# Channel-major inputs, sb keys as the first stage, memory stages moved behind the DeltaNet ones, in a hybrid decoder layer on 8 cores

## The chip, the cores and the metric

One Trainium2 chip. The same program runs on 8 cores; core c computes 64 of the 512 tokens and nothing passes between the cores. Times are device microseconds of the slowest core. A kernel's time is the median of its runs.

## The reference, cut to what matters

One layer, width 1024, 512 tokens, 256 memory tokens, 4 heads of 128, fp32.

```python
h = rms_norm(x, norm1_g)
[gdn q|k|v, z, a, b, sb q|k|v, mem q, gates] = h @ w_in
A: gated DeltaNet: causal conv (4 taps) + silu on q/k/v, l2norm of q/k, decay, chunked recurrence; out * silu(z)
B: stick-breaking attention with rms-normed sq, sk over the causal keys
C: softmax attention of rms-normed mem q into km, vm = rms_norm(mem, mem_norm_g) @ w_mem_kv
x = x + (sum_i sigmoid(gate_i) * (branch_i @ w_br_i)) @ w_o
x = x + square(relu(rms_norm(x, norm2_g) @ w_up)) @ w_down
```

## The kernel before, in words

**Stages.** All weights are streamed from HBM once, in units of 128 x 2048 fp32 (1 MB), in the order in which `Plan` lists the stages. A *context stage* (`context_stage`, for keys and values that every token needs) is cut in halves of 1024 weight columns. Each half is split into a high part (ScalarE, `high_part`, L969) and a low part (GpSimd, `low_part`, L551), both fp32r, kept in three buffers (`SPLIT`); a product takes three fp32r matmuls, high x high, high x low, low x high (`product`, L568 to L570). A half of `sbk`, `gdnk`, `gdnv` or `sbv` has 4 pieces (one for each bank) of 6 matmuls, a half of `memk` or `memv` has 2 such pieces. An *own stage* (`own_stage`, L643) multiplies a whole unit with the core's 64 tokens in plain fp32: `q`, `gate_mem`, `z`, `gate_sb`, `gate_gdn`, the branch products, `wo`, `up`, `down`. Order before: memk, memv, ab, gdnk, gdnv, gdnq, sbk, sbv, q, gate_mem, z, gate_sb, ... with the pieces of q and gate_mem woven between the halves of gdnk, gdnv and gdnq (`weave`).

**The activations.** The token rows of mem (2 tiles) and of x (4 tiles) are loaded as they are; step `norm_T` transposes a tile on TensorE (8 transposes, L670), VectorE multiplies by the gain (L1279), ScalarE makes the high part (L1033), VectorE (L1288) or GpSimd (L561) the low part, into memT and hT. ScalarE sums the squares (L1027). The row factor of the norm is applied to the results (`norm_rows`: one matmul L678 broadcasts it over partitions, and VectorE multiplies each gdnk and gdnv bank by it at L1202).

**Order of the work.** `make_timeline` writes one list of steps by hand; every engine walks through it and does its part of each step, in order. `dense` steps are the weight pieces. Behind the front come the DeltaNet steps: for each of 4 token tiles `gdn_gram` and `gdn_beta` (VectorE L1426 to L1442), then `solve_rows` and `solve` (VectorE L1466 and L1467, 15 rows one after the other), then inverse, u/w and the state recurrence. Between those steps stand pieces and attention steps of the list `FILLER`, as many before each step as `FILLED` says.

**Steps around the change.** `conv_taps` (VectorE, L1327, three taps for each channel tile), `silu` (VectorE L1338 after ScalarE's tanh L1058), `k_sums` (L703) and `sbk_sums` (L725), each 32 matmuls of one column, `decay_logits` and `decay_sums`, `k_norms`, `q_scale`, `memk_norms` and `memk_T` (norm and transpose of the memory keys). A norm factor is `rsqrt`, 12 small VectorE operations in a chain (L1185 to L1191).

**Queues and slots.** All loads are issued by SyncE in one fixed order; a load waits until its slot is free. Up to the end of `sbv` only three slots of 1 MB (`ring`) exist, then the seven of `late_ring` (they lie on hT and the split buffers), and after `sb_out` five more (`mixers`).

## Time and profile before

| | |
|---|---|
| median of 3 runs | 395.25 us |
| runs | 395.25, 391.1, 396.38 us |
| the profiled execution | 391.1 us, its slowest core's span 389.3 us |
| spans of the 8 cores | 382.3 to 389.3 us |
| mean granted TensorE clock | 0.969 to 0.991 |
| TensorE busy | 345.2 us (89%) |
| VectorE, ScalarE, GpSimd busy | 179.9, 110.4, 65.1 us |
| HBM read | 82.33 MB |

The profile describes the slowest core of one execution; the span is from its first to its last instruction, and 1.8 us of the execution's time lie outside it. Busy shares are averages over stages with different limits, so the stretches below are read one by one. A matmul of fp32 operands stands as two records, one of fp32r operands as one.

### The profile page before, as it was taken

How to read it: one execution, taken by the hardware profiler on the slowest of the kernel's cores; microseconds unless marked ns; L12 is line 12 of the kernel's file. 1: busy time of each engine (PE TensorE's matmuls, PEld its weight loads, DVE VectorE, ACT ScalarE, POOL GpSimd, SP SyncE). 2: the span in 40 equal slices, each digit the busy share in tenths (PEclk: the TensorE clock that was granted, in tenths of full speed). 3: DMA queues.
4: the chain of work that ended last, by engine and by line, in shares of the span. 5: the costliest groups of instructions: out<-in, count | busy, mean ns of one | idle time of the engine just before them, and what ended most of it. 6: DMA issues, size and time to landing. Idle time of an engine off the chain costs nothing.

```text
span 389.3 us, 4527 instructions; the slowest of 8 cores (382.3 to 389.3 us)
## 1 busy us (share of the span) xinstructions
PE 345.2 (89%) x1796; PEld 223.8 (57%) x1796; DVE 179.9 (46%) x373; ACT 110.4 (28%) x177; POOL 65.1 (17%) x33
## 2 busy tenths in 40 slices
PE   1696788999999999889999999999997799999754
PEld 1485545666568278777879679577673233333210
DVE  0658993008743937876752665453435211010100
ACT  2356760513523044453031222721221101010100
POOL 1356861422340013405000000000000000000000
PEclk9999996999998799999998999999999999999999
DMA  7993362168356365022009995651799999999993
GB/s 207 318 302 94 108 223 103 51 204 285 132 205 204 108 210 223 6 102 102 8 25 308 316 341 202 196 174 62 212 321 337 343 334 346 342 338 346 322 324 134
DMA packets 12581, 82.89 MB, mean 213 GB/s; under 512 B 1552, under 2 KB 1680, under 8 KB 3216
## 3 DMA queue, kind: packets, MB, share of 16 engines
q1 hardware_dynamic: 12560, 82.60, 64.1%
q8 instruction: 14, 0.23, 0.3%
q14 instruction: 7, 0.06, 0.1%
HBM read 82.33 MB, written 0.26 MB: 212 GB/s over the span
## 4 chain that ended last, share of the span: by engine, by line
PE 68%; DVE 12%; DMA 11%; POOL 3%; issue 3%; ACT 3%; SPq 0%; DVEq 0%; ACTq 0%
PE dense L643 17%; DMA mixers<-in_stream 9%; PE dense L568 7%; PE mixer L652 7%; PE dense L569 7%; PE dense L570 7%; PE mixer L643 4%; DMA small<-in_params 2%; PE dense L615 2%; POOL w_lo L551 2%; PE mixer L904 2%; PE mixer L887 2%; PE mixer L824 2%; PE mixer L650 2%; DVE slab_G L1441 1%
## 5 line engine op out<-in xcount | busy, mean ns | idle before, releaser
L551 POOL TENSOR_TENSOR w_lo<-ring,w_hi 128x1024 fp32r<-128x1024 f32 x24 | 59.0, 2466 | 112.2 <-ACT w_hi L969 112.2
L568 PE MATMUL dense<-hT,w_hi 128*128 128x512 f32 x96 | 40.4, 421 | 0.0
L569 PE MATMUL dense<-hT,w_hi 128*128 128x512 f32 x96 | 38.3, 399 | 0.0
L570 PE MATMUL dense<-hT,w_lo 128*128 128x512 f32 x96 | 38.2, 398 | 0.0
L643 PE MATMUL dense<-late_ring,slab_G 128*64 128x512 f32 x136 | 31.2, 597 | 5.3 <-DMA late_ring<-in_stream 5.3
L969 ACT ACTIVATE w_hi<-ring 128x1024 fp32r<-128x1024 f32 (+1 forms) x25 | 25.6, 1024 | 31.6 <-PE dense L570 19.2
L652 PE MATMUL mixer<-slab_G 128*128 128x128 f32 x192 | 27.6, 295 | 2.3 <-DVE slab_G L1495 2.3
L652 PEld LDWEIGHTS mixer<-slab_G 128*128 128x128 f32 x192 | 24.6, 203 | 7.2 <-issue 4.3
L643 PE MATMUL dense<-mixers,slab_G 128*64 128x512 f32 x104 | 23.6, 597 | 2.6 <-DMA mixers<-in_stream 2.3
L568 PEld LDWEIGHTS dense<-hT,w_hi 128*128 128x128 f32 x96 | 18.6, 194 | 9.1 <-issue 5.4
L643 PEld LDWEIGHTS dense<-late_ring,slab_G 128*64 128x64 f32 x136 | 9.1, 136 | 24.7 <-issue 15.3
L569 PEld LDWEIGHTS dense<-hT,w_hi 128*128 128x128 f32 x96 | 18.5, 193 | 4.0 <-issue 0.5
L570 PEld LDWEIGHTS dense<-hT,w_lo 128*128 128x128 f32 x96 | 18.5, 192 | 4.1
L568 PE MATMUL dense<-w_hi,memT 128*128 128x512 f32 x32 | 14.2, 445 | 6.9 <-POOL w_lo L551 5.2
L1327 DVE SCALAR_TENSOR_TENSOR conv_kv<-mixers,small,conv_kv 128x511 f32<-128x511 f32 (+2 forms) x24 | 19.6, 838 | 0.7 <-DVE mixers L1202 0.2
L643 PE MATMUL mixer<-ring,h_own 128*64 128x512 f32 x64 | 17.2, 663 | 0.7 <-DVE small L1321 0.7
L670 PE MATMUL mixer<-const,slab_G 128*128 128x128 f32 x48 | 8.1, 324 | 10.6 <-DMA slab_G<-in_mem 10.6
L643 PEld LDWEIGHTS dense<-mixers,slab_G 128*64 128x64 f32 x104 | 7.5, 136 | 17.2 <-issue 12.2
L1202 DVE TENSOR_TENSOR mixers<-dense,norm_rows 128x512 f32<-128x512 f32 x8 | 5.5, 692 | 19.8 <-PE dense L570 19.8
L1533 DVE COPY slab_G<-mixer 128x256 f32<-128x256 f32 x4 | 1.7, 425 | 26.7 <-PE mixer L941 26.7
L643 PE MATMUL dense<-late_ring,h_own 128*64 128x512 f32 x56 | 13.7, 604 | 0.0
L670 PEld LDWEIGHTS mixer<-const,slab_G 128*128 128x128 f32 x48 | 7.0, 171 | 11.7 <-issue 8.8
(265 smaller groups left out, 565.5 us busy)
## 6 DMA issues: line engine op xcount, KB each, us to landing
ring<-in_stream SPq DMA_DIRECT2D x33, 1024.0 KB, 7.4
late_ring<-in_stream SPq DMA_DIRECT2D x27, 1024.0 KB, 13.2
mixers<-in_stream SPq DMA_DIRECT2D x13, 1024.0 KB, 17.1
slab_G<-in_x SPq DMA_DIRECT2D x4, 512.0 KB, 12.7
ring<-in_stream SPq DMA_DIRECT2D x3, 512.0 KB, 5.8
slab_G<-in_mem SPq DMA_DIRECT2D x2, 512.0 KB, 7.8
const<-in_consts SPq DMA_DIRECT2D x1, 680.0 KB, 17.1
x_own<-in_x SPq DMA_DIRECT2D x2, 128.0 KB, 18.8
```

The lines of the kernel that those rows point to most:

```text
L551: pool.tensor_tensor(low, raw, high.bitcast(F32), ALU.subtract).then_inc(S["low"], 1)
L568: pe.matmul(dst, lhs[0], rhs[0], start=first, stop=False)
L569: pe.matmul(dst, lhs[0], rhs[1], start=False, stop=False)
L570: return pe.matmul(dst, lhs[1], rhs[0], start=False, stop=last)
L615: ins = pe.matmul(bank[0:QIN, :], h_own[:, kt, :], unit_ap(p["units"][kt // kts], kts)[:, kt % kts, :], start=kt == 0, stop=kt == KT - 1)
L643: ins = pe.matmul(bank[half_rows(half), 0:n], a, w[:, k, half * n:(half + 1) * n], start=first, stop=last)
L650: ins = pe.transpose(dst[:, h, :], lhs[:, h, :], ident)
L652: ins = pe.matmul(dst[:, h, :], lhs[:, h, :], rhs[:, h, :], start=True, stop=True)
L670: ins = pe.transpose(pah[2 * (n % 2) + half][:, k, :], norm_source(n)[:, half, k * P:(k + 1) * P], ident)
L824: ins = pe.matmul(pa[n % 4][:, r * 256:(r + 1) * 256], spread[row // 4][:, row % 4, :], blocks, start=True, stop=True)
L969: act.activation(high, raw, ACT.Copy).then_inc(S["high"], 1)
L1327: ins = dve.scalar_tensor_tensor(out=y[:, tap:], in0=copy[:, 0:SEQ - tap], scalar=conv_c[:, CONV - 1 - tap, H + c:H + c + 1], in1=y[:, tap ...
```

## The change

x and mem are also given channel-major by the host (in_x_T, in_mem_T: channel on the partition), so hT and memT are made from them without TensorE: for x ScalarE makes the high part with the gain, VectorE the low part (`split_x`); for mem VectorE makes both (`split_mem`). The token rows are still loaded, for the sums of squares. The stages stand in the order sbk, gdnk, ab, gdnv, gdnq, memk, then memv with gate_mem woven in, then sbv; q is woven into gdnv. The first half of sbk is loaded and split in two parts of 512 columns, and its matmuls are ordered part by part (`first_half`). sbk_sums and sbk_norms stand behind the first half of gdnk, memk_norms and memk_T directly before the first gdn_gram. FILLER loses sbk, sbk_sums and sbk_norms and gains memv and gate_mem.

```diff
+        self.context_stage("sbk", 512, H, 0)
+        self.context_stage("gdnk", 512, H, 0)
+        self.context_stage("ab", P, 1, 0)
+        self.context_stage("gdnv", 512, H, 0)
+        self.own_stage("gdnq", 4, KT, 0, whole=True)
         self.context_stage("memk", 512, MT, 0)
         self.context_stage("memv", 512, MT, MT)
...
+        self.own_stage("gate_mem", 2, KT, 0)
         self.context_stage("sbv", 512, TT, 0)
...
-        self.weave(["gdnk", "gdnv", "gdnq"], ["q", "gate_mem"], 2)
+        self.weave(["gdnv", "gdnq"], ["q"], 0)
+        self.weave(["memv"], ["gate_mem"], 0)
...
-FILLER = ["sbk"] * 16 + ["sbv"] * 16 + [
-    "z", "own_gram", "sbk_sums", "z", "q_sums", "sbk_norms", "q_norms", "gate_sb", "mem_scores", "gate_sb",
+FILLER = ["gate_mem", "memv", "memv"] * 4 + ["sbv"] * 16 + [
+    "z", "own_gram", "z", "q_sums", "q_norms", "gate_sb", "mem_scores", "gate_sb",
...
 FILLED = [
-    0, 5, 1, 0, 0, 3, 2, 2, 2, 1, 3,
-    3, 0, 9, 1, 1, 1, 1, 0, 1,
-    0, 1, 2, 1, 0, 1, 3, 1, 0, 0, 0, 0,
+    0, 6, 2, 0, 0, 4, 3, 2, 2, 1, 2,
+    2, 0, 3, 1, 1, 1, 0, 0, 1,
+    0, 1, 1, 1, 0, 1, 3, 1, 0, 0, 0, 0,
...
+    for k in range(4):
+        step("split_x", k)
+    for half in range(KT // 2):
+        dense(H)
+        if half < KT // 2 - 2:
+            step("split_x", 2 * half + 4)
+            step("split_x", 2 * half + 5)
+        elif half == KT // 2 - 2:
+            step("own_gains")
+    dense(H)
+    step("norm_squares", MT, N)
+    step("sbk_sums")
+    dense(H)
     step("norm", MT, N)
...
+    dense(H)
     step("norm_rows")
+    step("sbk_norms")
     dense_to("gdnk")
     for j in range(H):
         step("conv_taps", j)
+    dense_to("ab")
+    step("norm_squares", 0, MT)
+    dense(3)
+    step("decay_logits")
+    step("norm", 0, MT)
+    for k in range(KT):
+        step("split_mem", k)
     step("silu", 0)
+    dense(5)
+    step("decay_sums")
+    step("k_squares")
     dense_to("gdnv", 2)
     step("q_scale")
+    step("k_sums")
     dense_to("gdnv")
+    step("k_norms")
     step("q_T")
...
     step("q_rows_T")
+    dense_to("memk")
+    step("memk_norms")
+    for m in range(MT):
+        step("memk_T", m)
...
+            sp.dma_start(small[:, 0:n_par], params).then_inc(S["params_landed"], 16)
+            load_x_T(0)
+            load_part(slice(0, HALF // 2), S["first_part_landed"])
+            load_x_T(1)
+            load_part(slice(HALF // 2, HALF), S["first_half_landed"])
+            load_x_T(2)
+            load_part(slice(HALF, UNIT), landed[0])
+            load_x_T(3)
+            load(1)
+            load_x_T(4)
+            load(2)
+            sp.dma_start(const[:, :], consts[:, :]).then_inc(S["consts_landed"], 16)
+            for n in range(MT, N_NORM, 2):
+                load_norm(n)
+            sp.wait_ge(S["low_first"], 1)
+            load(3)
+            load(4)
+            sp.dma_start(raw_memT, mem_T.rearrange("p (k m) -> p k m", m=N_MEM)).then_inc(S["mem_T_landed"], 16)
...
                     if t == 0:
                         pe.wait_ge(S["q_T_ready"], 2)
+                        pe.wait_ge(S["head_ready"], MT)
...
+                elif what == "split_x":
+                    k = i[0]
+                    act.wait_ge(x_T_landed[[0, 1, 2, 2, 3, 3, 4, 4][k]], 16)
+                    act.activation(hT[:, 0, k, :], raw_xT[:, k, :], ACT.Copy, scale=g1[:, k:k + 1]).then_inc(S["x_hi"], 1)
...
+                elif what == "split_mem":
+                    k = i[0]
+                    dve.wait_ge(S["mem_T_landed"], 16)
+                    high, gain = memT[:, 0, k, :], gm[:, k:k + 1]
+                    link(dve.tensor_scalar(high, raw_memT[:, k, :], gain, None, ALU.mult))
+                    dve.scalar_tensor_tensor(out=memT[:, 1, k, :], in0=raw_memT[:, k, :], scalar=gain, in1=high.bitcast(F32),
+                                             op0=ALU.mult, op1=ALU.subtract).then_inc(S["mem_ready"], 1)
+                elif what == "split_x":
+                    k = i[0]
+                    dve.wait_ge(S["x_hi"], k + 1)
+                    dve.scalar_tensor_tensor(out=hT[:, 1, k, :], in0=raw_xT[:, k, :], scalar=g1[:, k:k + 1],
+                                             in1=hT[:, 0, k, :].bitcast(F32), op0=ALU.mult, op1=ALU.subtract)\
+                       .then_inc(S["x_ready"], 1)
```

## Rows read from the trace of the kernel before

**Rows 1.** Busy time of each engine by stretch; columns: us, PE, PEld, DVE, ACT, POOL, clock, DMA.

```profile
0.00:16.00 16.00, 3.91 (x16) 3.14 (x16) 4.23 (x8) 4.56 (x5) 4.91 (x6) 1.00 0.83 249
16.00:33.00 17.00, 16.82 (x77) 13.67 (x78) 10.60 (x23) 7.82 (x13) 6.63 (x4) 1.00 0.94 278
33.00:45.00 12.00, 6.78 (x30) 4.82 (x29) 11.23 (x13) 10.99 (x18) 11.75 (x7) 1.00 0.26 76
45.00:61.00 16.00, 12.55 (x55) 8.25 (x56) 14.11 (x27) 7.70 (x12) 9.57 (x5) 0.94 0.63 220
61.00:75.00 14.00, 13.45 (x52) 10.22 (x50) 2.13 (x9) 5.60 (x12) 2.38 (x1) 0.82 0.01 2
```

**Rows 2.** The same view around three falls of the clock.

```profile
60.10:65.80 5.70, 5.69 (x12) 3.80 (x12) 0.72 (x1) 0.60 (x1) 0.00 (x0) 0.50 0.17 72
...
209.40:213.70 4.30, 4.30 (x26) 4.18 (x25) 1.38 (x2) 0.00 (x0) 0.00 (x0) 0.62 0.98 290
```

**Rows 3.** Chain of waits: start us, us, what; the end of the kernel.

```profile
343.39 5.96 PE dense L643 x27
349.35 33.84 DMA mixers<-in_stream
383.24 1.96 PE dense L643 x8
```

**Rows 4.** Timeline of SyncE: the loads into the last five slots.

```profile
273.12 4.06 SPq L506 DMA_DIRECT2D mixers<-in_stream  x5
```

**Rows 5.** Group by line on the page: the transposes of the norm.

```profile
L670 PE MATMUL mixer<-const,slab_G 128*128 128x128 f32 x48 | 8.1, 324 | 10.6 <-DMA slab_G<-in_mem 10.6
```

**Rows 6.** Timeline: the first split on ScalarE, two context matmuls on TensorE.

```profile
7.03 1.06 ACT L969 ACTIVATE w_hi<-ring 128x1024 fp32r<-128x1024 f32 x1 [5.01 <-DMA ring<-in_stream]
71.21 0.39 PE L568 MATMUL dense<-hT,w_hi 128*128 128x512 f32 x1
71.44 0.39 PE L569 MATMUL dense<-hT,w_hi 128*128 128x512 f32 x1
```

**Rows 7.** Chain of waits: an own piece, sbk_sums and what follows it.

```profile
82.81 1.87 PE mixer L643 x8
...
205.78 3.55 PE dense L725 x32
209.33 4.41 PE mixer L652 x24
```

**Rows 8.** Timeline of VectorE, front: taps of both parts, silu, one norm factor's first operations.

```profile
91.27 11.17 DVE L1327 SCALAR_TENSOR_TENSOR conv_kv<-mixers,small,conv_kv 128x511 f32<-128x511 f32 x12 [0.16 <-DVE mixers L1202]
104.42 2.42 DVE L1338 SCALAR_TENSOR_TENSOR conv_kv<-mixers,conv_kv 128x2048 f32<-128x2048 f32 x1 [1.99 <-ACT mixers L1058]
107.48 1.70 DVE L1185 TENSOR_SCALAR small<-small 128x4 f32<-128x4 f32 x1
111.41 0.69 DVE L1375 TENSOR_TENSOR mixers<-mixers,small 128x512 f32<-128x512 f32 x1
128.17 9.01 DVE L1327 SCALAR_TENSOR_TENSOR conv_kv<-mixers,small,conv_kv 128x511 f32<-128x511 f32 x12
```

**Rows 9.** Timeline: VectorE's decay step beside ScalarE's, and an operation of 256 columns.

```profile
71.44 0.18 DVE L1313 SCALAR_TENSOR_TENSOR small<-small 128x16 f32<-128x16 f32 x1 [3.68 <-ACT small L1049]
156.73 0.43 DVE L1363 SCALAR_TENSOR_TENSOR q_y<-mixers,q_y 128x256 f32<-128x256 f32 x1 [0.49 <-ACT mixers L1080]
```

**Rows 10.** Timeline of VectorE: first gram step and the end of the solve.

```profile
139.47 1.13 DVE L1426 TENSOR_SCALAR slab_G<-mixer,small 128x128 f32<-128x128 f32 x4 [1.76 <-PE mixer L797]
147.71 0.69 DVE L1436 TENSOR_TENSOR slab_G<-slab_G,mixer 128x512 f32<-128x512 f32 x1 [5.20 <-PE mixer L805]
197.61 0.69 DVE L1481 TENSOR_TENSOR slab_G<-slab_G,const 128x512 f32<-128x512 f32 x1
```

**Rows 11.** Timeline: a low part on GpSimd, and a VectorE operation beside another.

```profile
93.01 2.84 POOL L551 TENSOR_TENSOR w_lo<-ring,w_hi 128x1024 fp32r<-128x1024 f32 x1 [6.59 <-ACT w_hi L969]
...
162.62 2.03 DVE L1441 TENSOR_TENSOR slab_G<-slab_G,const 128x512 f32<-128x512 f32 x1
```

More of the change, by code:

```diff
@@ L77, in weave @@
             order.append(p)
-            if p["stage"] == stages[-1]:
+            if p["stage"] == stages[-1] and p["last"]:
                 order += moved
@@ L227, in make_timeline @@
     step("q_rows_T")
+    dense_to("memk")
+    step("memk_norms")
+    for m in range(MT):
+        step("memk_T", m)
     filler = []
-    pieces = {name: iter(plan.pieces_of(name)) for name in ("sbk", "sbv", "z", "gate_sb", "gate_gdn", "br_sb")}
+    pieces = {name: iter(plan.pieces_of(name)) for name in ("memv", "gate_mem", "sbv", "z", "gate_sb", "gate_gdn", "br_sb")}
     for name in FILLER:
@@ L529, in _ @@
                   .then_inc(S["x_own_landed"], 16)
[L530 removed]
+            for u in range(5, len(UNITS)):
                 load(u)
@@ L551, in low_part @@
                 pool.tensor_tensor(low, raw, high.bitcast(F32), ALU.subtract).then_inc(S["low"], 1)
-            for n in range(SPLIT - 1):
+            part = slice(HALF // 2, HALF)
+            pool.wait_ge(S["high"], 1)
+            pool.tensor_tensor(w_lo[:, 0, part], slot_ap[0][:, part], w_hi[:, 0, part].bitcast(F32), ALU.subtract)\
+                .then_inc(S["low"], 1)
+            for n in range(1, SPLIT - 1):
                 low_part(n)
@@ L570, in product, with first_half @@
                 return pe.matmul(dst, lhs[1], rhs[0], start=False, stop=last)
+            def first_half():
+                for k in range(2):
+                    x_high, x_low = hT[:, 0, k, :], hT[:, 1, k, :]
+                    w_high, w_low = (w[:, 0, k * 512:(k + 1) * 512] for w in (w_hi, w_lo))
+                    for part, (w, a) in enumerate([(w_high, x_high), (w_high, x_low), (w_low, x_high)]):
+                        if part == 0:
+                            pe.wait_ge(S["high" if k else "high_first"], 1)
+                            pe.wait_ge(S["x_hi"], k + 1)
+                        elif part == 1:
+                            pe.wait_ge(S["x_ready"], k + 1)
+                        else:
+                            pe.wait_ge(S["low" if k else "low_first"], 1)
+                        for j in range(H):
+                            ins = pe.matmul(banks[j][:, :], w[:, j * P:(j + 1) * P], a, start=k + part == 0, stop=False)
+                            if k == 1 and part == 2:
+                                ins.then_inc(S["piece_done"], 1)
             def context_piece(p):
```

228 lines of the change are left out of this document (78 added, 150 removed).

## The prediction

> **What bounds the kernel now.** I read the page's shares first, then the end of the chain of waits, then the stretches, then the timeline of each engine up to 216 us. The end is a transfer: from 349.35 the chain holds one load wait of 33.84 us, and only 8 matmul records and one VectorE operation follow it [rows 3]. That does not make the kernel a transfer problem as a whole. The loads that run without a gap to the end begin when the last five slots open, at 273.12 [rows 4], and they can't begin before TensorE has used up enough earlier units, which it does in the order of the list of steps. So the end moves with the moment at which TensorE reaches that place, one for one. What decides that moment is the front and the DeltaNet part, where TensorE has little idle time but not none: of the first 16 us it is busy 3.9, in 33 to 45 it is busy 6.8 of 12, in 45 to 61 it is busy 12.6 of 16, and from there on it is almost full [rows 1]. Idle up to 75 us: 12.1 + 0.2 + 5.2 + 3.4 + 0.6 = 21.5 us. Later two other things bound it: VectorE's chain of gram steps and the solve, which ends at 198.3 [rows 10], beside TensorE's pieces, and the clock, which stands at 0.50 (1.2 GHz) for 5.7 us after an idle of 3.4 us and at 0.62 for 4.3 us after the one-column matmuls of sbk_sums [rows 2].
>
> **The prices.** A context matmul takes 0.227 us from start to start [rows 6], so a half of 24 takes 5.45 us and a stage of four such halves 21.8 us; memv (48 matmuls) 10.9 us; an own piece 1.87 us; sbk_sums 3.6 us [rows 7]; the 48 transposes 8.1 us [rows 5]. Three taps on four channel tiles take VectorE 9.0 us alone and 11.2 us with one low part of GpSimd beside them [rows 8, 11]. A norm factor is 12 small operations, 3.9 us in one case (from 107.48 to 111.41) of which 1.5 are a wait of the first: 2.4 us without it [rows 8].
>
> **Part 1: from the start to the first gram step, now at 139.0** (TensorE's transposes end with VectorE's L1426 at 139.47 [rows 10]).
> - Work on TensorE: sbk comes in (+21.8), memv goes behind (-10.9), gate_mem's four pieces too (-7.5), the transposes go (-8.1), sbk_sums comes in (+3.6). Sum -1.1 us. The row loads that stay feed only ScalarE's sums; the two new loads (2 MB of x, 1 MB of mem) fall where loads have room, as the DMA share of 0.26, 0.63 and 0.01 in the stretches from 33 to 75 shows [rows 1], so I price them at nothing; if that cover is gone, 3 MB at the 278 GB/s of a stretch with share 0.94 are 11 us.
> - Clock: the stretch at 0.50 behind norm_rows goes, since its idle goes (half of 5.7, -2.9); the slow stretch behind sbk_sums comes in (0.38 of 4.3, +1.6). Sum -1.3 us.
> - Idle that goes: -21.5 us.
> - Idle that comes. (a) Start: the first split now stands at 7.03 with 0.58 MB loaded ahead of it [rows 6]; parameters, one tile of x and one part of weights are 0.57 MB, so again 7.0, then two splits of 512 columns: first matmul at 7.8. In the later halves of sbk VectorE's low parts of x compete with GpSimd's of the weights: 1.2 more (0 to 2.7). 9.0 us. (b) decay_sums: from the end of gdnk TensorE has ab (16 matmuls, 3.7), a piece of q and two of gdnv (4.6), the small logits step (0.3), and four of gdnv with a piece of q (7.3), in all 15.9 us; VectorE has the last evacuation 1.1, taps 11.2, logits 0.7, then ScalarE 3.7 [rows 9], then 0.4: 17.1, or 19.3 with a second low part beside the taps. 1.2 to 3.4, I take 2.5. (c) k_sums: TensorE reaches it 10.5 us later (a piece of q and six of gdnv, and decay_sums); VectorE has 0.4, the memory norm 2.4, split_mem 16 operations of 256 columns (0.43 for one of that size [rows 9], 0.2 for the cheaper of the pair at the least; about 6), silu 2.4, and ScalarE the squares 1.9: 13.1 us and 2.2 more for each low part that runs beside. 0.9 to 7.1, I take 4.0, nearer to the row without such a wait. (d) Handovers of q_T, gdnq and the first memk piece, whose banks are emptied just before: 1.7 (0.7 to 3). (e) memk_norms: nothing is queued on TensorE between the last memk piece and memk_T. Evacuation 1.35, sum 0.65, norm factor 2.4, scaling 0.7, transposes and copy 1.1: 6.2 us (5.3 to 8.6). Before, memv covered this. Sum of (a) to (e): 23.4 us (15.8 to 32.6).
> - First gram step: 139.0 - 1.1 - 1.3 - 21.5 + 23.4 = 138.5.
>
> The front gives back nearly all that it gains: its removed idle is large, but VectorE gets split_mem and the key taps just ahead of what TensorE waits for.
>
> **Part 2: to the end of the solve, now 59.3 us long.** VectorE waits 5.20 us for the beta transposes of the first tile [rows 10], which stand on TensorE behind five context pieces (6.8 us). There are six pieces there now, two of them gate_mem: 9.2 us, +2.4. TensorE has just been idle for 6 us and so runs at 1.2 GHz: from rows 2 up to +2.9, I take +2.4. The fourth gate_mem unit is loaded into a slot that comes free only when the last half of memv is split: 0 to 3, I take +1.5. The inverse no longer waits for the nine pieces that cover the solve: -0.7. Sum +5.6. TensorE's smaller filling (3 pieces, not 9, in the solve) costs nothing in itself, as VectorE's chain is the bound; it leaves TensorE idle for some 7 us.
>
> **Part 3: behind the solve.** sbk_sums is gone from a stretch where TensorE is the bound: -3.6, and its slow clock -1.6. The idle in the solve brings a slow stretch of its own: +2.9 (0 to 2.9). Sum -2.3. From z on the steps stand as before, and the transfers that bound the end follow.
>
> **Sum:** -0.5 + 5.6 - 2.3 = +2.8 us, against the profiled execution's 391.1 (span 389.3 and 1.8 around it): 393.9. That execution is the fastest of the three and 4.15 us under their median; I put the difference on the median: 395.25 + 2.8 = 398.0 us.
>
> **A rule weighed.** The taps took 2.2 us more where one low part of 2.84 us ran beside them, and a VectorE operation with both operands in SBUF took 2.03 us beside a low part against 0.69 for the same size [rows 8, 10, 11]; in the stretch from gdnk to k_sums I count one such meeting in (b) and at most one in (c). The Trainium skill (SBUF — State Buffer, SBUF: two separate sides) states it as an exclusive lock, which whoever starts first (GpSimd, or a VectorE operation with two SBUF inputs) keeps for its whole instruction, while the other stands still. By that rule no meeting in the stretch is free, and the time goes towards rival 2; with the meetings that I count it stays 398.0.
>
> **The rivals.**
> 1. *Faster: the stalls stay at their lower ends.* 15.8 us of new idle instead of 23.4 (-7.6), no load wait and half the clock cost in part 2 (-2.7), half of it in part 3 (-1.4): 398.0 - 11.7 = 386.3. For it: 5.2 us of VectorE's wait at the first gram step, and the removed idle and transposes are certain. Against it: stall (e) has no cover at all. 0.22.
> 2. *Slower: VectorE stands still while GpSimd makes low parts.* Each meeting costs about 2.2 us [rows 8, 11]. Four or five low parts fall between the end of gdnk and k_sums, where VectorE is now late. It decides from the point where VectorE's list there (13.1 us) is longer than TensorE's 10.5, which it is. Stalls at their upper ends (+9.2) and one more low part in the gram chain (+1.5): 398.0 + 10.7 = 408.7. 0.22.
> 3. *Nothing moves: the transfers bound the end anyway.* The last 33.84 us are a load wait [rows 3]. If the stream were bound from much earlier, a shift in front would be swallowed: 395.3. Against it: the issues at 273.12 waited for TensorE's side. 0.08.
> The forecast's own case has 0.48.
>
> **How the numbers follow.** A measurement of this kernel can tell about 2% from no change: 387.3 to 403.2. Faster: most of rival 1 and a little of the forecast's, 0.21. Slower: rival 2 and the upper end of the forecast's case (its own range is 389 to 406), 0.26. Within: 0.53. Range 385 to 408, which takes in most of both rivals.
>
> **What would show it.** First matmul near 7.8 us; sbk ends near 32; a wait of 1 to 3 us at decay_sums and of about 4 at k_sums; an idle of about 6 us before memk_T, with the clock at 0.5 behind it; the first gram step near 138.5; TensorE idle for 7 us in the solve; from there to the end the same length as before less 2. The prediction is wrong if the first gram step is before 132 or after 146, or if the end does not follow it.

## The result and the profile after

The kernel after takes 412.31 us (median of 12 runs, 410.5 to 417.9) against 393.9 us (median of 13, 391.1 to 396.5) for the kernel before: a ratio of 1.0465, interval 1.0423 to 1.0508. It is slower, and 4.3 us above the upper end of the range.

In many runs one or more pairs of neighbouring cores run at a lower granted clock (mostly 0.87 to 0.92) and need 8 to 40 us more, so kernels are compared below by the median span of the cores whose mean clock is 0.925 or more. Less the same median of the kernel before I call this the *distance*. For the kernel after it is +21.5 us (406.1 against 384.6), but this 384.6 comes from the session of the first experiments; from the session of the 12 runs only the profiled execution of the kernel before has a list of its cores (median 387.0, so +19.1). The profiled executions stand 21.3 us apart by their slowest cores, the medians of the runs 18.4.

Stretches of the kernel after (core 4, the slowest), columns as in [rows 1]; the first five answer to it.

```profile
0.00:16.00 16.00, 7.97 (x24) 5.65 (x24) 4.32 (x8) 6.12 (x8) 3.54 (x6) 1.00 0.84 204
16.00:33.00 17.00, 12.15 (x42) 9.50 (x43) 9.19 (x5) 5.40 (x7) 8.24 (x4) 0.80 1.00 339
33.00:45.00 12.00, 12.00 (x55) 9.91 (x54) 0.00 (x0) 9.22 (x15) 4.80 (x2) 1.00 0.98 304
45.00:61.00 16.00, 16.00 (x82) 13.77 (x81) 4.94 (x14) 2.48 (x6) 2.67 (x2) 0.89 0.41 137
61.00:75.00 14.00, 12.33 (x53) 6.97 (x51) 10.54 (x23) 6.37 (x9) 3.29 (x2) 1.00 0.07 30
90.00:105.00 15.00, 13.82 (x48) 9.57 (x48) 12.87 (x33) 3.91 (x5) 2.39 (x1) 0.79 0.41 141
105.00:121.00 16.00, 15.33 (x62) 11.47 (x63) 4.07 (x9) 3.59 (x5) 4.75 (x2) 0.68 0.20 66
```

Idle time from 33 to 61 is gone, as forecast. But from 16 to 33, where TensorE had only 0.2 us of idle time in [rows 1], it now stands 4.85 us (17.00 less 12.15), and four of the seven stretches have a clock of 0.68 to 0.89. The DMA share from 16 to 45 is 1.00 and 0.98, so the loads have used up the room that they had there.

The most useful view is the same one cut at three events: the first gram step, the transpose of the finished inverse, the end. First the kernel before (core 0), then after (core 4).

```profile
0.00:138.84 138.84, 117.16 (x491) 78.27 (x492) 77.85 (x141) 54.69 (x79) 50.34 (x27) 0.95 0.55 178
138.84:198.99 60.15, 57.10 (x286) 47.44 (x285) 43.75 (x100) 22.93 (x41) 14.72 (x6) 1.00 0.30 105
198.99:389.30 190.31, 170.94 (x1025) 98.13 (x1023) 58.34 (x133) 32.80 (x58) 0.00 (x0) 0.99 0.82 272
```

```profile
0.00:153.82 153.82, 123.27 (x491) 87.89 (x491) 85.77 (x159) 56.91 (x86) 44.13 (x23) 0.89 0.53 175
153.82:222.97 69.15, 58.10 (x267) 42.13 (x267) 39.72 (x99) 19.58 (x31) 14.26 (x6) 0.92 0.32 107
222.97:410.60 187.63, 167.49 (x992) 94.08 (x992) 56.63 (x120) 32.19 (x57) 0.00 (x0) 0.99 0.82 276
```

The *front*, up to the first gram step, is 15.0 us longer: TensorE's idle time went from 21.7 to 30.6 us, and its busy time from 117.2 to 123.3, though by the forecast it has 1.1 us less work, as the granted clock fell from 0.95 to 0.89. (Busy time times clock is 111.3 and 109.7 us: 1.6 less, so the work did shrink.) The *gram phase*, from there to the inverse, is 9.0 us longer (idle 3.1 to 11.1). The rest is 2.7 us shorter. The medians of all eight cores say the same: first gram step at 136.8 and 151.4 us, gram phase 60.1 and 69.3.

The waits of the front, from the timeline of the kernel after: TensorE at sbk's third half, ahead of it ScalarE, GpSimd and VectorE; then TensorE at ab, at decay_sums, at k_sums, and at memk_T, behind v's taps. Between them stands a small VectorE operation that met a low part.

```profile
6.37 0.75 DVE L1304 SCALAR_TENSOR_TENSOR hT<-mixers,small,hT 128x512 fp32r<-128x512 f32 x1 [2.98 <-ACT hT L1051]
6.90 3.78 PE L599 MATMUL dense<-hT,w_hi 128*128 128x512 f32 x8 [6.90 <-ACT w_hi L981]
19.66 1.06 ACT L989 ACTIVATE w_hi<-ring 128x1024 fp32r<-128x1024 f32 x1 [5.78 <-DMA ring<-in_stream]
20.80 2.38 POOL L565 TENSOR_TENSOR w_lo<-ring,w_hi 128x1024 fp32r<-128x1024 f32 x1 [4.48 <-ACT w_hi L989]
21.37 2.36 DVE L1304 SCALAR_TENSOR_TENSOR hT<-mixers,small,hT 128x512 fp32r<-128x512 f32 x1 [7.29 <-ACT hT L1051]
26.63 0.77 PE L581 MATMUL dense<-hT,w_hi 128*128 128x512 f32 x1 [4.47 <-DVE hT L1304]
...
69.60 3.83 PE L618 MATMUL dense<-hT,w_hi 128*16 128x512 f32 x16 [1.67 <-DVE mixers L1224]
90.20 0.61 PE L714 MATMUL mixer<-small,const 128*128 128x16 f32 x2 [3.78 <-DVE small L1338]
92.73 2.23 DVE L1213 SCALAR_TENSOR_TENSOR small<-small 128x2 f32<-128x2 f32 x1
105.67 6.21 PE L721 MATMUL mixer<-const,mixers 128*128 128x1 f32 x32 [1.64 <-ACT mixers L1092]
129.17 17.40 DVE L1351 SCALAR_TENSOR_TENSOR conv_kv<-mixers,small,conv_kv 128x511 f32<-128x511 f32 x12
132.15 2.40 POOL L565 TENSOR_TENSOR w_lo<-ring,w_hi 128x1024 fp32r<-128x1024 f32 x1 [12.11 <-ACT w_hi L989]
150.98 1.97 PE L677 MATMUL mixer<-const,mixers 128*128 128x128 f32 x8 [8.00 <-DVE mixers L1323]
```

The low part of x takes VectorE 0.75 us alone and 2.36 us where GpSimd had begun first: it ends 0.55 us behind GpSimd. The operation of two columns at 92.73 takes 2.23 us where its like beside no low part take 0.16. The taps take 17.40 us where the same twelve took 9.01 [rows 8]; four low parts (one is shown) of 2.4 us lie within them, 9.6 us in all, and VectorE lost 8.4. The memk norms are queued behind them.

Clock behind these waits (windows of the kernel after; the last line is the kernel before, core 0, behind its own k_sums):

```profile
26.60:30.00 3.40, 3.37 (x8) 2.72 (x9) 3.40 (x3) 0.00 (x0) 2.12 (x1) 0.50 0.98 328
92.00:95.50 3.50, 3.50 (x10) 2.65 (x9) 3.18 (x6) 0.62 (x3) 2.39 (x1) 0.50 0.00 0
105.00:106.00 1.00, 0.33 (x3) 0.34 (x4) 0.00 (x0) 1.00 (x2) 0.00 (x0) 1.00 0.00 0
105.00:112.00 7.00, 6.33 (x34) 6.32 (x36) 0.00 (x0) 1.56 (x2) 2.35 (x1) 0.61 0.00 0
112.00:116.00 4.00, 4.00 (x9) 1.08 (x8) 0.00 (x0) 0.46 (x1) 0.00 (x0) 0.50 0.00 0
153.82:158.00 4.18, 4.18 (x16) 3.02 (x18) 2.26 (x8) 1.64 (x3) 0.18 (x1) 0.53 0.00 0
...
124.00:126.00 2.00, 2.00 (x10) 1.37 (x11) 0.77 (x5) 0.00 (x0) 0.00 (x0) 0.50 0.04 8
```

So not one slow stretch of 5.7 us as in [rows 2], but one behind each of the waits of 4.47, 3.78 and 8.00 us (5, 6 and 7 us long, the last reaching into the gram phase), and one of 10 us that begins inside k_sums at about 106.5, 1 us after its start at full clock. Behind the wait of 1.67 us at 69.60 the clock stayed at 1.00. A fall inside k_sums is not new: core 0 of the kernel before has one of 7 us from 124 on, with no wait ahead of it, and its core 4 has none.

The gram phase: VectorE at the first beta, ScalarE's high part and the tanh of silu queued behind it, TensorE at the fourth gate_mem unit and at the end of the solve.

```profile
167.48 0.69 DVE L1460 TENSOR_TENSOR slab_G<-slab_G,mixer 128x512 f32<-128x512 f32 x1 [9.51 <-PE mixer L822]
170.50 1.06 ACT L989 ACTIVATE w_hi<-ring 128x1024 fp32r<-128x1024 f32 x1 [7.29 <-DMA ring<-in_stream]
171.47 1.89 ACT L1080 ACTIVATE mixers<-conv_kv 128x2048 f32<-128x2048 f32 x1
174.35 1.56 PE L670 MATMUL dense<-ring,h_own 128*64 128x512 f32 x4 [2.11 <-DMA ring<-in_stream]
...
222.97 1.12 PE L677 MATMUL mixer<-const,slab_G 128*128 128x128 f32 x4 [7.30 <-DVE slab_G L1505]
```

The wait of 9.51 us answers to the 5.20 of [rows 10]. TensorE ran at 0.53 of its clock from 153.82 to 158.00, which is part of it. The end has the form of [rows 3, 4], later by 20.3 us at the issue; first the chain of waits, then SyncE's timeline:

```profile
369.02 35.47 DMA mixers<-in_stream
404.53 1.96 PE dense L670 x8
```

```profile
293.43 3.80 SPq L506 DMA_DIRECT2D mixers<-in_stream  x5
```

### The profile page after: what moved, and what is told of

Same layout as the page of the kernel before. It is cut to its first block, busy times and chain, and to the rows that moved or that the text cites. A ratio compares the mean times of both kernels' runs of the same rounds, so it can differ in the third digit from the quotient of the medians.

```text
span 410.6 us, 4420 instructions; the slowest of 8 cores (403.2 to 410.6 us)
## 1 busy us (share of the span) xinstructions
PE 348.9 (85%) x1748; PEld 224.1 (55%) x1748; DVE 182.1 (44%) x377; ACT 108.7 (26%) x174; POOL 58.4 (14%) x29
## 4 chain that ended last, share of the span: by engine, by line
PE 53%; DVE 24%; DMA 14%; ACT 3%; issue 3%; SPq 1%; POOL 1%; DVEq 0%; ACTq 0%
PE dense L670 17%; DMA mixers<-in_stream 9%; DVE conv_kv L1351 7%; PE mixer L679 7%; DMA ring<-in_stream 6%; PE dense L581 4%; PE dense L582 4%; PE dense L583 4%; PE mixer L677 2%; PE mixer L921 2%; PE mixer L904 2%; PE mixer L841 2%; PE mixer L721 2%; DVE mixers L1224 1%; DVE small L1213 1%
## 5 line engine op out<-in xcount | busy, mean ns | idle before, releaser
L565 POOL TENSOR_TENSOR w_lo<-ring,w_hi 128x1024 fp32r<-128x1024 f32 x23 | 56.6, 2463 | 115.8 <-ACT w_hi L989 115.8
L581 PE MATMUL dense<-hT,w_hi 128*128 128x512 f32 x88 | 38.6, 438 | 5.9 <-DVE hT L1304 4.5
L582 PE MATMUL dense<-hT,w_hi 128*128 128x512 f32 x88 | 37.0, 420 | 0.0
L583 PE MATMUL dense<-hT,w_lo 128*128 128x512 f32 x88 | 36.6, 416 | 0.0
L1351 DVE SCALAR_TENSOR_TENSOR conv_kv<-mixers,small,conv_kv 128x511 f32<-128x511 f32 (+2 forms) x24 | 30.0, 1270 | 0.7 <-DVE mixers L1224 0.2
L679 PE MATMUL mixer<-slab_G 128*128 128x128 f32 x192 | 26.1, 283 | 2.3 <-DVE slab_G L1519 2.3
L679 PEld LDWEIGHTS mixer<-slab_G 128*128 128x128 f32 x192 | 23.0, 191 | 7.3 <-issue 4.3
L581 PEld LDWEIGHTS dense<-hT,w_hi 128*128 128x128 f32 x88 | 18.3, 208 | 14.9 <-POOL w_lo L565 6.7
L670 PE MATMUL dense<-mixers,slab_G 128*64 128x512 f32 x104 | 23.6, 597 | 3.1 <-DMA mixers<-in_stream 2.8
L583 PEld LDWEIGHTS dense<-hT,w_lo 128*128 128x128 f32 x88 | 18.1, 206 | 4.2
L1304 DVE SCALAR_TENSOR_TENSOR hT<-mixers,small,hT 128x512 fp32r<-128x512 f32 x8 | 11.9, 1536 | 14.0 <-ACT hT L1051 14.0
L670 PE MATMUL dense<-ring,h_own 128*64 128x512 f32 (+1 forms) x72 | 15.6, 564 | 2.1 <-DMA ring<-in_stream 2.1
L581 PE MATMUL dense<-w_hi,hT 128*128 128x512 f32 x32 | 13.8, 432 | 0.0
L582 PE MATMUL dense<-w_lo,hT 128*128 128x512 f32 x32 | 12.9, 405 | 0.0
```

Source lines behind the costliest of these rows:

```text
L565: pool.tensor_tensor(low, raw, high.bitcast(F32), ALU.subtract).then_inc(S["low"], 1)
L581: pe.matmul(dst, lhs[0], rhs[0], start=first, stop=False)
L582: pe.matmul(dst, lhs[0], rhs[1], start=False, stop=False)
L583: return pe.matmul(dst, lhs[1], rhs[0], start=False, stop=last)
L670: ins = pe.matmul(bank[half_rows(half), 0:n], a, w[:, k, half * n:(half + 1) * n], start=first, stop=last)
L679: ins = pe.matmul(dst[:, h, :], lhs[:, h, :], rhs[:, h, :], start=True, stop=True)
```

## The experiments

Theory O: the order leaves waits without cover, and each brings a stretch at the lower clock. Theory L (rival 2): GpSimd's low parts hold VectorE. Theory I, for the run on inputs alone: making the parts of x and mem on VectorE, beside GpSimd's low parts, is what costs. The table has the spans and the distance, each with the kernel before in its own session (but for the first row, as said above), and, from the profiled execution, the first gram step (median of all eight cores) and the length of the gram phase (median of the cores at a clock of 0.925 or more), all in us. The kernel before has 136.8 and 60.1 there.

| kernel | spans here / before | distance | first gram step | gram phase |
|---|---|---|---|---|
| after; again in another session | 406.1 / 384.6; 407.0 / 388.2 | +21.5; +18.8 | 151.4; 152.5 | 69.3; 68.9 |
| before without low parts | 371.4 / 384.6 | -13.2 | 124.8 | 57.8 |
| after without low parts | 386.3 / 384.6 | +1.7 | 135.9 | 66.2 |
| x split early | 401.4 / 384.6 | +16.8 | 146.5 | 68.1 |
| v's taps late | 405.2 / 388.9 | +16.3 | 150.3 | 69.8 |
| v's taps late, filler moved | 399.3 / 384.6 | +14.7 | 149.1 | 69.5 |
| sbk norms and mem split late | 396.4 / 385.4 | +11.0 | 142.2 | 68.7 |
| first half whole | 404.4 / 385.4 | +19.0 | 151.4 | 68.8 |
| old order, new inputs | 387.0 / 385.4 | +1.6 | 137.0 | 60.1 |
| four repairs; again | 388.4 / 385.4; 391.8 / 388.9 | +3.0; +2.9 | 134.4; 137.1 | 67.9; 67.2 |
| after, gate_mem early | 406.4 / 387.0 | +19.4 | 157.4 | 64.1 |
| four repairs, gate_mem early | 391.6 / 387.0 | +4.6 | 145.5 | 60.3 |
| the same, memv ahead of memk_T | 393.7 / 387.0 | +6.7 | 148.9 | 58.3 |
| four repairs, five pieces ahead of memk_T; again | 386.1 / 388.9; 387.9 / 388.2 | -2.8; -0.3 | 138.9; 138.9 | 58.0; 58.0 |
| four repairs without low parts | 379.7 / 388.9 | -9.2 | 131.2 | 62.0 |

The distance of the kernel after is taken as 20.2, the middle of the two. It moved through its base, and so in part does every other: 384.6 and 388.9 both come from chip 2, less than an hour apart, and in the sessions with 387.0, 388.9 and 388.2 a fifth to two fifths of the counted cores of the kernel before ran at 0.925 to 0.95. Its cores at 0.96 or more have medians of 384.6, 385.4, 386.1, 386.4 and 386.9 in the five sessions. So a distance across sessions is good to about 2.5 us only.

**Low parts left out, in after and in before.** From the fourth half on GpSimd makes 32 of 1024 columns; the rest of the low weights is stale, so that part of the products is left out.

```diff
+                elif n >= SPLIT:
+                    raw, high, low = raw[:, 0:32], high[:, 0:32], low[:, 0:32]
```

> The changed kernel, in which GpSimd subtracts only 32 of 1024 columns of a low part from the fourth half on (the rest of the low buffers keeps old values, so this part of the computation is left out). Theory L (VectorE stands still while GpSimd makes low parts, and the new order makes it wait where it is late): the taps of v fall from 17.4 to about 9 us, those of k from 13.2 to 9, and the kernel is 15 us or more faster than the changed one, near 395. Theory O (the order of the steps leaves TensorE without cover, whoever is late): the taps shorten but the idle before memk_T and behind the first gram step stays, and no more than 6 us are gained (over 405).

> The same omission in the kernel before. Theory L: GpSimd's low parts stand beside less VectorE work there, so the gain is small, 5 us at most (388 or more). Theory O says nothing here. If this one gains as much as the changed kernel does, the lock is not what the change brought.

After gained 17 to 20 us, before 13.2. Without low parts the two still stand 14.9 us apart (386.3, from six cores, and 371.4, same session), so of the difference only 4 to 7 us go with them. The taps of v fell as theory L said, from the 17.40 us above to 9.02:

```profile
112.43 9.02 DVE L1353 SCALAR_TENSOR_TENSOR conv_kv<-mixers,small,conv_kv 128x511 f32<-128x511 f32 x12
```

Theory L alone falls, as a size: it gave the kernel before 5 us at most. Theory O missed too, as it gave the kernel after 6 us at most. The omission also takes away TensorE's own waits for low parts, in the front of the kernel before 2.99, 1.18 and 1.05 us, so the 13.2 us are not the price of the lock alone.

**x split early.** Splits 4 and 5 stand ahead of sbk, 6 and 7 behind its first half.

```diff
-    for k in range(4):
+    for k in range(6):
         step("split_x", k)
     for half in range(KT // 2):
         dense(H)
-        if half < KT // 2 - 2:
-            step("split_x", 2 * half + 4)
-            step("split_x", 2 * half + 5)
+        if half == 0:
+            step("split_x", 6)
+            step("split_x", 7)
```

> The changed kernel with split_x 4 and 5 ahead of the first pieces and 6 and 7 behind the first half, so that VectorE's low parts of x come before GpSimd's row of three. Theory L: the wait of 4.5 us at the third half of sbk and the slow clock behind it (2.5 us) go, sum -7 us: 405. Rival: TensorE waits for the weights' load and low part instead (loads of 1 MB land about 19.7), and the end moves less than 2 us.

Distance +16.8: 2 to 5 us back. On core 6 sbk_sums began at 38.68 in place of 42.09, the first gram step at 146.06 in place of 150.86. The rival, that TensorE would wait there for the weights' loads instead, did not come true: a wait for a low part of 0.85 us is left on core 0, 2.69 on core 1. In the kernel with all four repairs TensorE is busy without a gap from 16 to 33, at full clock:

```profile
16.00:33.00 17.00, 17.00 (x76) 13.74 (x75) 9.11 (x5) 8.95 (x13) 10.52 (x5) 1.00 1.00 331
```

**v's taps behind the memk norms, with and without a moved filler.** The taps of the last two heads go behind memk_norms (both runs); in the second the filler rows change too.

```diff
-    for j in range(2, H):
-        step("conv_taps", H + j)
     dense(1)
     step("q_rows_T")
     dense_to("memk")
     step("memk_norms")
+    for j in range(2, H):
+        step("conv_taps", H + j)
...
-    0, 6, 2, 0, 0, 4, 3, 2, 2, 1, 2,
-    2, 0, 3, 1, 1, 1, 0, 0, 1,
+    0, 1, 3, 0, 0, 4, 3, 2, 2, 1, 2,
+    2, 0, 7, 1, 1, 1, 0, 0, 1,
```

> The kernel after with v's last two rounds of taps behind the memk norms on VectorE, the filler rows as they were. The run with this and the denser filler lost 6.8 us. Taps took 17.40 us beside four low parts and memk_norms stood behind them, with TensorE waiting 8.00. Theory L: most of the 6.8 is the taps' place, first gram near 147 to 149 and 401 to 403 us on undisturbed cores. Theory O': most of it is the filler row, then under 2 us less than 406.

> The changed kernel with the last two taps of v moved behind memk_norms, and one piece instead of six before the first beta step, the five put into later gaps (one ahead of silu, four into the solve). Theory O: VectorE's 9.5 us wait for beta goes and its chain starts earlier: -2 us before the first gram step and -6 to -8 us up to the solve, 402 to 404. Theory L: VectorE only does the moved taps in that time, the chain ends where it did, and less than 3 us are gained (409 or more).

+16.3 and +14.7, together 5.5 us back. How much of it is the taps' place and how much the filler's is open. By the distances it is 3.9 and 1.6, but the two runs stand on the bases 388.9 and 384.6; the spans themselves (406.1 or 407.0, then 405.2, then 399.3) would give the filler the larger part, as would the base of 386.4 (+18.8). The first gram step moved by 1.1 and 1.2 us. What the place of the taps does is seen in the timeline of the first (core 0): six taps take 4.55 us behind the low parts and 6.68 beside one, and TensorE waits 5.25 at memk_T in place of 8.00.

```profile
126.14 6.68 DVE L1351 SCALAR_TENSOR_TENSOR conv_kv<-mixers,small,conv_kv 128x511 f32<-128x511 f32 x6
145.19 1.97 PE L677 MATMUL mixer<-const,mixers 128*128 128x128 f32 x8 [5.25 <-DVE mixers L1323]
145.65 4.55 DVE L1351 SCALAR_TENSOR_TENSOR conv_kv<-mixers,small,conv_kv 128x511 f32<-128x511 f32 x6
```

**sbk_norms, the memory norm and split_mem behind decay_sums.** All are VectorE's, and nothing needs them before memk and sb. In the kernel after sbk_norms alone holds VectorE from 63.76 to 68.77, ahead of the gdnk banks that ab waits for, and of the taps.

```diff
     step("norm_rows")
-    step("sbk_norms")
...
-    step("norm", 0, MT)
-    for k in range(KT):
-        step("split_mem", k)
     step("silu", 0)
     dense(5)
     step("decay_sums")
+    step("sbk_norms")
     step("k_squares")
+    step("norm", 0, MT)
+    for k in range(KT):
+        step("split_mem", k)
```

> The changed kernel with sbk_norms, the memory norm and split_mem moved behind decay_sums alone. They stood between TensorE's work and what it waits for: 1.7 us at ab, 3.8 at decay_sums, 1.6 at k_sums, and the slow clock behind. Theory O: -5 us (407). Theory L: the taps behind are as late as before because of the low parts, and less than 2 us are gained.

+11.0: 8 to 10 us back, the largest of all, and more than either theory had put on it. On core 0 k_sums began at 96.72 in place of 103.27, without a wait ahead of it (in the kernel after 2.91 us), and took 3.63 us in place of 5.19, as the clock stayed at 1.00 through it; the first gram step stood at 140.75 in place of 150.42. The wait of 8.00 us at memk_T is the same in both.

**The first half whole, not in quarters.** One load, one high part and one low part of 1024 columns for sbk's first half, in the order of any other half.

```diff
-                    for k, signal in enumerate(["high_first", "high"]):
...
+                    act.activation(w_hi[:, 0, :], slot_ap[0][:, 0:HALF], ACT.Copy).then_inc(S["high"], 1)
```

> The changed kernel with its first half loaded, split and multiplied like any other half. The two-part start lets TensorE begin at 6.9 us; whole, it begins near 12. If the start counts one for one the kernel is 2 to 5 us slower than the changed one (415); if the third half waits for VectorE's low parts at 26.6 in any case, it is the same within 1 us.

+19.0, within the scatter of the kernel after. The first matmul moved from 6.90 to 12.52 us (core 4), and nothing of that reached the first gram step (median 151.4 in both) or the end. But the third half does not wait for x here, as it did above: on this core TensorE works without a gap from 12.52 to sbk_sums, and begins that at 41.73 in place of 45.34. (On cores 0, 1, 2, 5 and 7 it begins at 41.3 to 44.6, in the kernel after at 41.3 to 45.3.)

```profile
16.00:33.00 17.00, 17.00 (x75) 14.01 (x74) 7.06 (x5) 7.28 (x10) 8.67 (x5) 1.00 0.99 314
```

So the early start came back as a wait further on, with the slow clock behind it. Both kernels stand idle for nearly the same time up to sbk_sums, 12.5 and 12.9 us.

**Old order, new inputs.** The order, filler and stages of before, with split_mem and split_x in place of norm_T and its 48 transposes.

> The channel-major inputs alone: the order of the stages, weave, FILLER and FILLED of the kernel before, with split_mem and split_x in place of norm_T. Theory O (the order of the stages is what costs): this kernel is faster than the one before, since 8.1 us of transposes and much of the first 12 us of idle go and nothing else moves: 8 to 16 us faster, 378 to 386. Theory I (making the parts on VectorE beside GpSimd is what costs): not faster than before, 392 or more, since VectorE's splits fall behind the low parts of weights here too.

```profile
43.09 1.06 ACT L963 ACTIVATE w_hi<-ring 128x1024 fp32r<-128x1024 f32 x1 [9.76 <-DMA ring<-in_stream]
46.63 0.79 PE L577 MATMUL dense<-w_hi,memT 128*128 128x512 f32 x1 [10.67 <-POOL w_lo L565]
33.00:45.00 12.00, 2.96 (x13) 2.12 (x12) 6.29 (x19) 2.24 (x4) 0.78 (x1) 0.82 0.94 288
```

+1.6: by the number theory I's answer, "not faster", but not by its cause. TensorE's busy time ahead of the first gram step fell by 9.5 us (116.4 to 106.9, medians of eight cores), as its transposes are gone, and its idle time rose by 9.7 (20.4 to 30.1). The lines (core 1) show where most of it lies (the kernel before waits 5.2 us there in three parts): at 46.63 TensorE has stood for 10.67 us, for the low part of a half that ScalarE could split only at 43.09, when its load had landed, with the DMA share at 1.00 from 16 to 33 and at 0.94 here. All eight cores have this wait, of 8.7 to 12.0 us. So in the old order the new loads eat what the transposes gave; that it is their 3 MB that fill the queue is read from the share and not tested by itself. The prediction had priced them at nothing, and at 11 us if their cover were gone. In the new order that cover held but for one place (below), TensorE being full from 33 to 61. As this kernel stands level with before, the 20 us come only with the new order.

**Four repairs together:** x split early, v's taps late, the filler moved, VectorE's long steps behind decay_sums, each as above.

> The changed kernel with four repairs of its order: split_x earlier, the last taps of v behind memk_norms, one piece instead of six before the first beta, and sbk_norms and split_mem moved behind what TensorE waits for. Theory O: the gains of the parts add up, 4.7 and 6.8 us as measured and 5 for the rest, so 16 us faster than the changed kernel, near 396. Theory L: what is left is the lock, and the last move only shifts VectorE's work: 11 us at most, 400 or more.

> The kernel with the four repairs again, on the same chip as the other three, so that they are compared side by side: 3 us above the kernel before, as it was.

+3.0 and +2.9 on two chips; in the second the ratio of whole runs was 1.0124 (1.0014 to 1.0233). The single gains (3.4, 5.5, 9.2) sum to 18.1, the joint one is 17.2: within their scatter they add up. Stretches up to the first gram step, to the inverse, to the end (core 7, the fastest):

```profile
0.00:132.94 132.94, 114.09 (x490) 81.83 (x491) 77.45 (x156) 57.54 (x86) 44.66 (x23) 0.96 0.59 202
132.94:200.10 67.16, 59.26 (x267) 43.07 (x267) 44.21 (x103) 19.58 (x31) 14.28 (x6) 0.93 0.30 110
200.10:383.10 183.00, 166.91 (x992) 94.19 (x992) 56.67 (x120) 32.16 (x57) 0.00 (x0) 0.99 0.82 283
```

By the medians the front is now 2.4 us shorter than in before, and in the second session no shorter. What is left sits in the gram phase, 67 to 68 us against 60.1, of which the rest of the kernel gives 5 to 6 back (184 to 185 against 190.3).

**gate_mem out of the gram phase**, in after and in the repaired kernel; then also memv's first four pieces ahead of memk_T.

```diff
-        self.own_stage("gate_mem", 2, KT, 0)
+        self.own_stage("gate_mem", 2, KT, 5)
...
-        self.weave(["memv"], ["gate_mem"], 0)
+        self.weave(["gdnk", "gdnv", "gdnq"], ["gate_mem"], 3)
...
-FILLER = ["gate_mem", "memv", "memv"] * 4 + ["sbv"] * 16 + [
+FILLER = ["memv"] * 8 + ["sbv"] * 16 + [
...
-    0, 6, 2, 0, 0, 4, 3, 2, 2, 1, 2,
+    0, 5, 1, 0, 0, 3, 2, 2, 2, 1, 2,
```

> The kernel after with one edit: gate_mem's four pieces come out of the filler among the gram steps and are woven into the last half of gdnk and three halves of gdnv (bank 5, as in the kernel before), so their four loads of 1 MB are asked for where the load queue has room, and the first beta has five pieces ahead of it. Theory O (order: uncovered waits and late loads): gram to transposed inverse was 69.2 us and falls to 61 to 63 (before: 60.1), the first gram stays at 153.8 or comes up to 2 later for 8 us of pieces that partly fill waits, and undisturbed cores come to 398 to 401 us against 406.1. Theory L (only the low parts on the shared ports hold VectorE): the phase shortens by no more than the 8 us of pieces that leave it, the first gram comes 8 later, and the time stays within 2 us of 406.

> The four repairs together (x split early, VectorE's long steps of sbk and mem behind decay_sums, v's taps behind the memk norms, filler moved) and gate_mem woven early. Those four alone gave 388.4 us on undisturbed cores, with gram to transposed inverse 67.2. Theory O: that stretch falls to 60 to 62, the first gram stays near 133 to 135, and the time comes to 382 to 385, level with the kernel before (384.6). Theory L: within 2 us of 388.

> As the run with the four repairs and gate_mem early, and four pieces of memv stand between memk and the transposes of memk_T, so that TensorE works while VectorE makes memk_norms, a wait of 5.24 us before. Theory O: 2 to 5 us less than that run, 378 to 382 on undisturbed cores, so below the kernel before by 3 to 6. Theory L, or a chain of VectorE and ScalarE that sets the length of the gram phase whatever stands beside it: no more than 1 us less.

+19.4, +4.6, +6.7: theory O missed all three, and none of them gained anything against its kernel without the edit. The gram phase did get shorter (64.1, 60.3 and 58.3 us, where 61 to 63 and 60 to 62 were expected of the first two), but the front got longer by 6, by 8 to 11, and by 12 to 14 us. The gram phase of after and of the repaired kernel with gate_mem early (cores 2, in the second the core with the shortest front):

```profile
159.32:221.39 62.07, 48.79 (x234) 39.71 (x235) 41.61 (x99) 18.98 (x30) 14.45 (x6) 0.94 0.15 51
```

```profile
0.00:139.59 139.59, 120.41 (x523) 83.76 (x523) 77.81 (x156) 58.09 (x87) 44.01 (x23) 0.97 0.68 222
139.59:199.83 60.24, 49.03 (x234) 40.03 (x235) 48.61 (x103) 18.88 (x30) 14.65 (x6) 0.97 0.16 53
```

Against core 7 of the repaired kernel 10.2 us of busy time left the gram phase and it became only 6.9 shorter, with 3.3 us more idle; the front took 6.3 of them and became 6.7 longer, with idle as before (19.2 against 18.9). The pieces went into places where TensorE was not idle. The gram phase stays at 57 to 64 us though TensorE's busy time in it falls to 45 to 51. That VectorE's chain (busy 48.6 of 60.2) holds it there is argued from this; no run tests it alone.

**Five pieces into the one wait that has no cover.** Four repairs, and two halves of memv with one gate_mem piece between memk_norms and memk_T.

```diff
-        self.weave(["memv"], ["gate_mem"], 0)
+        self.weave(["memv"], ["gate_mem"], 1)
...
-    0, 6, 2, 0, 0, 4, 3, 2, 2, 1, 2,
-    2, 0, 3, 1, 1, 1, 0, 0, 1,
+    0, 1, 2, 0, 0, 4, 3, 2, 1, 1, 1,
+    2, 0, 5, 1, 1, 1, 0, 0, 1,
...
         step("conv_taps", H + j)
+    dense(5)
     for m in range(MT):
```

> The four repairs (388.4 us on undisturbed cores, 3.0 above the kernel before beside it) with four of memv's eight pieces and one of gate_mem between memk and the transposes of memk_T; the other three of gate_mem stay among the gram steps. In the run with the four repairs TensorE stood 5.24 us for memk_norms and 3.84 for a gate_mem load. Theory O: both go, 3 to 6 us less, so 0 to 3 under the kernel before. Rival P (the work only changes its place: a stretch that is filled here is missing as filler in the gram phase, as the run with gate_mem early showed, where the gram phase lost 7 us and the stretch ahead of it gained 7): the first gram comes 4 to 7 later, gram to transposed inverse is 4 to 7 shorter, the time within 2 of 388.

> The four repairs with five pieces between memk and memk_T, a second time with five rounds. On undisturbed cores it was 2.8 us below the kernel before beside it (386.1 against 388.9), and its two whole runs without a disturbed die took 388.6 and 391.8 us against 391.8 to 396.5. If that holds it comes 0.5 to 1% below the kernel before here as well: 382 to 387 on undisturbed cores, by the chip. If the gain was the chip's scatter, it lies within 1 us of the kernel before.

-2.8, then -0.3, against the +3.0 and +2.9 of the four repairs: on average 4.5 us less, and 5.7 less in the one session that has both, as theory O had it (3 to 6). Rival P, that the work only changes its place, named the direction of both stretches: the first gram step came 2 to 5 us later and the gram phase became 9 to 10 shorter. But they do not cancel. TensorE's idle time in the front fell from 20.4 us to 16.7. Level with the kernel before is what can be said. By whole runs, which go by the slowest core, it is not ahead: medians of 399.8 against 396.1 us, and of 409.4 against 395.7.

**Four repairs without low parts** (the same part left out as above).

> The four repairs, and from the fourth half on GpSimd makes the low part of 32 of 1024 columns only (the rest of the low weights is left stale, so that part of the products is left out). The kernel before lost 13.2 us by the same omission (384.6 to 371.4), the kernel after 19.8. If the repairs took VectorE's steps out from under the low parts, this kernel gains about as much as the kernel before, 12 to 15: 373 to 376. If they only filled waits that order made and the lock still costs what it did, it gains 18 to 20: 368 to 370.

12.1 us less than the repaired kernel beside it, 13.2 being what before gains. So the repaired kernel loses no more by its low parts than before does; what the order had added to their cost, 4 to 7 us, is gone with the repairs.

**The kernel after again.**

> The kernel after, unchanged, beside the same chip's kernel before and the repaired one: 21 us (19 to 23) above the kernel before on undisturbed cores, as it was at first. This is the base for the runs with one edit, which ran on other chips: where the difference here is another by more than 2 us, their gains are to be read with that uncertainty.

+18.8, just under the band that it was given (19 to 23). The kernel itself moved by 0.9 us (406.1 to 407.0), its base by 3.6.

## Why the prediction was wrong

By the profiled executions 393.9 us were forecast and 412.4 measured. The 18.5 us that are missing are four terms: 8.5 of clock and 7.0 of idle time in part 1, 3.4 in part 2, and -0.4 in part 3.

- *What bounds the kernel*: right. The last load followed TensorE's place in the list: it was issued 20.3 us later, and the stretch from the inverse to the end kept its length but for 2.7 us (part 3 said 2.3).
- *Part 1, work and idle that goes*: right, as far as it shows. Busy time times clock fell by 1.6 us for the 1.1 forecast, and the idle time from 33 to 61 is gone.
- *Part 1, clock*: **this step failed.** It took off 1.3 us. With 1.1 us less work the front is busy 6.1 us more, so the clock cost 7.2: 8.5 us missed. I had priced the slow stretch that goes and the one behind sbk_sums, and none behind the waits that I had listed myself, though [rows 2] show one behind a wait of 3.4 us. They came behind three of them, (a), (b) and (e), with 2.4, 3.1 and 1.4 us of cost in the front (half of each stretch at 0.50), and the one inside k_sums is 10 us long where the kernel before has 7.
- *Part 1, idle that comes*: **mis-sized.** 23.6 us (0.2 left of before and 23.4) against 30.6. (a) said 9.0; up to 33 us TensorE is idle for 12.9. The start was right (6.90 for 7.8) and the third half was not: ScalarE's and VectorE's splits of x stand in the list behind the weight splits, and a VectorE one beside a low part takes 2.36 us, not 0.75. (b) 2.5, measured 3.78. (c) 4.0, measured 1.64, since TensorE came to it late itself. (d) 1.7, measured 1.56. (e) 6.2, measured 8.00, as v's taps in front of it took 17.40 us in place of 9.0 with four low parts within them. I had counted low parts only up to k_sums. Not in the list at all: 1.67 us at ab, behind sbk_norms, and 0.87 between memk_T and the gram step.
- *Part 2*: +5.6, measured +9.0. TensorE's beta transposes began 12.95 us after its gram step, 4.8 more than before, as summed (2.4 + 2.4). The load wait was priced at 1.5; TensorE itself waited 2.11 us for it, and in another place, on ScalarE, the high part waiting 7.29 us for its load stands in front of silu's tanh. The idle in the solve was right (7.3 for 7).
- *The cover of VectorE's steps*: the sentence that the front gives back what it gains as "VectorE gets split_mem and the key taps just ahead of what TensorE waits for" was right in kind. Moving these and sbk_norms gave 8 to 10 us, where (b) and (c) had 6.5 in all: I had left sbk_norms out of the list ahead of decay_sums.
- *The median*: 4.15 us, as before's profiled execution was the fastest of three, were carried over to the forecast. The profiled execution of after (412.43) stood at its median (412.31), so the medians differ by 18.4 and the profiled ones by 21.3.
- *The rivals*: rival 2 (408.7) was the nearest, in sign and in place. Its mechanism is there, at about the price per meeting that it gave (8.4 us for four), but it makes 4 to 7 us of the 20; the order's waits and the clock behind them make the larger part. It was given 0.22 and ought to have been joined with the clock: both speak when waits grow, so their costs come together. Rival 3 fell with the issue that moved by 20.3 us.
- *The loads*: priced at nothing. In the front of this kernel one trace of them can be seen: ScalarE waits 5.78 us for a load before its split at 19.66, and the splits of x for the third half stand behind it; with x split early the wait there is gone. How much of (a) is the loads' and how much the list's is open. In the old order the same inputs bring a wait of 10.67 us, so the cover was a matter of the order.

**The rule weighed.** The trace agrees with the exclusive lock of the Trainium skill (SBUF — State Buffer, SBUF: two separate sides): the low part of x begun 0.57 us behind GpSimd's ended 0.55 us behind it, and the taps lost 8.4 us to 9.6 us of low parts. That no meeting is free was true; my count was not. For the stretch from gdnk to k_sums I had two at most, and there were three: two low parts within the taps of k, which took 13.17 us, and the one at 92.73. Four more lay within the taps of v, behind that stretch.

## What to carry to other kernels

When an order is changed, write out for each new wait the whole queue of the engine that is waited for, from its last idle moment on, with every low part of GpSimd that falls beside it, and price the slow clock behind each wait as part of that wait. Work moved under a wait helps only where the engine is idle; a repair pays by moving what nobody needs yet (here sbk_norms and split_mem) out of the queue ahead of what TensorE waits for. A faster start is worth nothing if it comes back as a wait further on. And loads that are free in one order of the stages can cost all that they bring in another, so look at the DMA share of the stretch into which they fall.

## What the runs showed of the hardware

The granted clock answers to short waits. It stood at 0.50 (1.2 GHz) from 26.6 to 30.0 us, behind a wait of 4.47 us in an otherwise full stage, while a wait of 1.67 us at 69.60 left it at 1.00. All slow stretches together cost some 7 us more in the front than in that of the kernel before. It can also fall inside the 32 one-column matmuls of k_sums. In the kernel after, where they stand behind a wait of 1.64 us, it went from 1.00 to 0.50 at about 106.5 us and stayed there to 116 with TensorE busy throughout. In the kernel before, where no wait stands ahead of them, it fell on core 0 and not on core 4; in the kernel with VectorE's steps moved, without a wait either, it stayed at 1.00 on core 0.

Beside one of GpSimd's low parts of 2.4 us, a VectorE operation of 0.16 us took 2.23, one of 0.75 took 2.36, and twelve taps of 9.0 us took 17.40 beside four. Leaving most of the low parts out made even the kernel before 13.2 us faster, of 385.

The median core of the kernel before moved from 384.6 to 388.9 us between two sessions on the same chip, more than most single edits are worth, so each needs its own base, and cores of the same clock in both.
